# Squares of the difference outputs: from ScalarE to GpSimd, summed by VectorE

**Profile.** How to read it: one execution, slowest core, us unless ns; L and a number is a source line. 1 busy time by engine, 2 the same in 40 slices (tenths; PEclk the granted TensorE clock), 3 DMA queues, 4 the chain that set the end, 5 groups by cost and what they waited for, 6 DMA issues and landing times. The chain is left out here.

```text
span 2394.2 us, 40924 instructions
## 1 busy us (share of the span) xinstructions
PE 2328.6 (97%) x16479; PEld 2154.5 (90%) x16479; DVE 1493.5 (62%) x2403; ACT 1077.1 (45%) x2141; POOL 193.2 (8%) x161
## 2 busy tenths in 40 slices
PE   7999999899999999999999999999999999999999
PEld 6877877799999999999998787778999999999998
DVE  5335567686664865856653564787676668467473
ACT  5533356644442642533345343674444345344252
POOL 1430000100003000000125200010000120000000
PEclk8999999999999999999999999999999999999999
DMA  9324252032235122331341152202222422323222
GB/s 282 111 68 154 90 168 80 22 100 65 72 114 159 54 89 71 89 106 54 91 139 53 51 188 94 68 1 71 80 80 80 157 81 71 106 59 102 66 72 84
DMA packets 246698, 224.03 MB, mean 94 GB/s; under 512 B 6976, under 2 KB 232336, under 8 KB 246000
## 3 DMA queue, kind: packets, MB, share of 16 engines
q1 hardware_dynamic: 242528, 219.25, 29.4%
q0 software_dynamic: 512, 0.66, 0.3%
q10 hardware_dynamic: 3472, 1.52, 0.2%
HBM read 211.70 MB, written 9.70 MB: 92 GB/s over the span
## 5 line engine op out<-in xcount | busy, mean ns | idle before, releaser
L2352 ACT ACTIVATE ring_high<-raw 128x512 fp32r<-128x512 f32 (+1 forms) x278 | 158.2, 609 | 253.0 <-PE ps L2708 146.2
L2496 DVE TENSOR_TENSOR ring_low<-raw,ring_high 128x512 fp32r<-128x512 f32 (+1 forms) x278 | 204.4, 760 | 74.9 <-ACT ring_high L2352 70.7
L2778 PE MATMUL ps<-hH,ring_low 128*128 128x320 f32 x640 | 198.0, 309 | 0.3
L2778 PE MATMUL ps<-hH,ring_high 128*128 128x320 f32 x640 | 197.8, 309 | 0.0
L2778 PE MATMUL ps<-hL,ring_high 128*128 128x320 f32 x640 | 197.8, 309 | 0.0
L359 PE MATMUL ps<-wH,hL 128*128 128x512 f32 (+1 forms) x460 | 177.6, 386 | 5.1 <-DVE wL L874 2.6
L1561 DVE SCALAR_TENSOR_TENSOR xT<-ps,mod,xT 128x512 f32<-128x512 f32 (+1 forms) x128 | 64.0, 545 | 189.4 <-PE ps L2708 189.4
L359 PE MATMUL ps<-wH,hH 128*128 128x512 f32 (+1 forms) x460 | 171.0, 372 | 0.0
L2708 PE MATMUL ps<-gH,ring_low 128*128 128x320 f32 x704 | 160.9, 310 | 0.3 <-DVE xT L1561 0.3
L2708 PE MATMUL ps<-gH,ring_high 128*128 128x320 f32 x704 | 160.4, 309 | 0.0
L2708 PE MATMUL ps<-gL,ring_high 128*128 128x320 f32 x704 | 160.4, 309 | 0.0
(11 more groups left out here) (384 smaller groups left out, 6233.0 us busy)
## 6 DMA issues: line engine op xcount, KB each, us to landing
raw<-in_w_in SPq DMA_DIRECT2D x56, 1024.0 KB, 5.4
raw<-in_w_ffn_in SPq DMA_DIRECT2D x88, 512.0 KB, 5.2
gmod<-in_w_mod SPq DMA_DIRECT2D x16, 1024.0 KB, 5.7
modw<-in_w_mod SPq DMA_DIRECT2D x16, 1024.0 KB, 6.0
raw<-in_w_ffn_out SPq DMA_DIRECT2D x16, 1024.0 KB, 5.5
b_raw<-in_w_branch SPq DMA_DIRECT2D x22, 512.0 KB, 4.2
head_w<-in_w_mod SPq DMA_DIRECT2D x8, 1024.0 KB, 12.6
raw<-in_w_out SPq DMA_DIRECT2D x8, 1024.0 KB, 6.3
```

The lines of the kernel that those rows point to most:

```text
L2352: nc.scalar.activation(ring_block(m.ring_high, b, src.shape[1], src.shape[2]), src, ACT.Copy).then_inc(m.sem("w_high"), 1)
L2496: nc.vector.tensor_tensor(ring_block(m.ring_low, b, nk, cols), src, ring_block(m.ring_high, b, nk, cols).bitcast(F32), ALU.subtract).then_ ...
L2778: last = nc.tensor.matmul(m.ps[:, plan.banks[n, 0][BANK[what]], 0:HALF], w[:, k, :], a[:, k, :], start=(first and k == 0 and q == 0), stop ...
```

**Starting point.**

- median of 3 runs: 2397.18 us (2396.67 to 2400.28)
- span of the profiled execution, on its page (its own device time is not listed): 2394.2 us
- TensorE matmul busy: 2328.6 us, 97%
- VectorE busy: 1493.5 us, 62%
- ScalarE busy: 1077.1 us, 45%
- GpSimd busy: 193.2 us, 8%
- the two attention stages in the span: about 320 to 467 us and 1490 to 1638 us

**Task.**

```python
def diff_block(q, k, v, lam):
    s = jnp.einsum('bqhmd,bshmd->bhmqs', q, k).astype(jnp.float32) * (HEAD_DIM ** -0.5)
    p = jax.nn.softmax(s, axis=-1)
    p = p[:, :, 0] - lam * p[:, :, 1]
    return jnp.einsum('bhqs,bshe->bqhe', p.astype(v.dtype), v)
...
def rms_norm(x, g):
    x32 = x.astype(jnp.float32)
    y = x32 * lax.rsqrt(jnp.mean(x32 * x32, axis=-1, keepdims=True) + EPS)
    return (y * g.astype(jnp.float32)).astype(x.dtype)
...
    d_out = sweep_query_blocks(lambda qb: diff_block(qb, dk_all, dv_all, lam), dq)
    diff_out = (rms_norm(d_out, p['diff_sub_norm'][l]) * (1.0 - lam_init)).reshape(b, n, BRANCH_W)
```

**Change tried.** ScalarE's squares are taken out. GpSimd writes the square of each output with a multiplication of its own, into one buffer that holds four heads of each query tile, and does so before its multiplication by the gain. VectorE adds the squares of a query tile's four heads with one reduction over 4x128 elements to four columns, four steps after the tile's last differential step; for the last latent tile and for the context tile, this is behind the loop, ahead of the stage's last small operations (affine). The new buffer lies at offset 0, in the space of xT, which is written out to memory ahead of the stage and read back after it. The semaphore of the squares is now raised and waited for by GpSimd itself, and waited for by VectorE.

```diff
--- before.py
+++ after.py
@@ -206,7 +206,7 @@
         self.e = at("e", [P, 3, 2 * T], a)
         self.eT = at("eT", [P, 2, 10, P], a + 15360)
         self.a_st = at("a_st", [P, 36, 7], a + 25600)
-        self.o_sq = at("o_sq", [P, 2, P], a + 26624)
+        self.o_sq = at("o_sq", [P, TT, 4, P], 0)
         self.a_q = place("a_q", [P, 4, 16])
 
         self.oH = at("oH", [P, 4, T], x0, F32R)
@@ -1229,6 +1229,7 @@
     o_chunk = {x[2]: c for c, x in enumerate(chunks) if x[2] is not None}
     mod_chunk = {x[3]: c for c, x in enumerate(chunks) if x[3] is not None}
     turn_chunk = {x[6]: c for c, x in enumerate(chunks) if x[6] is not None}
+    last_of = {qt: max(s for s, x in enumerate(steps) if x[1] == qt and x[0] in ("diff", "ctx diff")) for qt in range(TT)}
     squares = [sum({"diff": 1, "ctx diff": 2}.get(k, 0) for k in kind_of[:s]) for s in range(S)]
 
     def freed(c):
@@ -1383,9 +1384,11 @@
         def _(pool):
             for s, (kind, qt, j) in enumerate(steps):
                 if kind in ("diff", "ctx diff"):
+                    pool.wait_ge(*freed(o_chunk[s]))
                     for i in range(1 if kind == "diff" else 2):
+                        o = m.rq[:, 4 + j + i, qt, :]
+                        nc.gpsimd.tensor_tensor(m.o_sq[:, qt, j + i, :], o, o, ALU.mult).then_inc(m.sem("o_squared"), 1)
                         pool.wait_ge(m.sem("o_squared"), squares[s] + i + 1)
-                        o = m.rq[:, 4 + j + i, qt, :]
                         nc.gpsimd.tensor_tensor(o, o, m.subn[:, L, :], ALU.mult).then_inc(m.sem("pool_order"), 1)
 
         @block.scalar
@@ -1421,16 +1424,6 @@
                         ins = nc.scalar.activation(m.rq[:, j, POS[qt], :], bank(c)[:, n * P:(n + 1) * P], ACT.Copy)
                     ins.then_inc(m.sem("chunk_copied_act"), 1)
 
-            def square(s):
-                kind, qt, j = steps[s]
-                act.wait_ge(*freed(o_chunk[s]))
-                for i in range(1 if kind == "diff" else 2):
-                    g, n = (j + i) * TT + qt, squares[s] + i
-                    if n >= 2:
-                        act.wait_ge(m.sem("o_squared"), n - 1)
-                    nc.scalar.activation(m.o_sq[:, n % 2, :], m.rq[:, 4 + j + i, qt, :], ACT.Square,
-                                         accum_out=m.sml[:, g:g + 1]).then_inc(m.sem("o_squared"), 1)
-
             exp(0, 0)
             exp(0, 1)
             for c in first_mods:
@@ -1445,11 +1438,8 @@
                     exp(i + 1, 1)
                 for c in own[1:]:
                     copy(i - 1, c)
-                if i >= 3 and kind_of[i - 3] in ("diff", "ctx diff"):
-                    square(i - 3)
                 if i == (35 if more else 28):
                     next_high(nc, m, act, nxt)
-            square(S - 1)
 
         @block.vector
         def _(dve):
@@ -1511,6 +1501,11 @@
                 ins.then_inc(m.sem("e_ready"), 1)
                 return done
 
+            def sum_squares(qt, last):
+                dve.wait_ge(m.sem("o_squared"), squares[last] + (2 if kind_of[last] == "ctx diff" else 1))
+                order.step(nc.vector.tensor_reduce(m.sml[:, 0:4 * TT].rearrange("p (j t) -> p t j", t=TT)[:, qt, :],
+                                                   m.o_sq[:, qt, :, :], AX.X, ALU.add))
+
             def out(s, src):
                 kind, qt, j = steps[s]
                 if kind == "gqa":
@@ -1544,9 +1539,15 @@
                         if o is not None:
                             ins = out(o, bank(c)[:, n * P:])
                         ins.then_inc(m.sem("chunk_copied_dve"), 1)
+                for qt, last in last_of.items():
+                    if i == last + 4:
+                        sum_squares(qt, last)
                 if i == (36 if more else 30):
                     next_low(nc.vector, m, dve, nxt)
             dve.wait_ge(*freed(max(turn_chunk.values())))
+            for qt, last in last_of.items():
+                if last + 4 >= S + 2:
+                    sum_squares(qt, last)
             order.step(affine(nc, m, dve, order, L, 1))
             if more:
                 order.step(affine(nc, m, dve, order, L + 1, 0))
```

**Outcome.** About level: a run takes 0.17% more time than it did.

The changed kernel takes 2404.08 us (median of 16 runs, 2401.62 to 2407.25), the kernel before 2400.11 us (16 runs, 2396.67 to 2404.25). The ratio is 1.0017, 95% interval 1.001 to 1.0024: 4.1 us slower, 2.4 to 5.8.

A forecast was written before the change was run, and what follows sets the result against it. TensorE was taken to set the pace in the attention stages. Two layers of -1.2, +1.0 and +1.2 us sum to +2.0 us, taking 2397.2 to about 2399 us, range 2395 to 2403.

The forecast's parts named there:

- the squares taken off ScalarE: Attention loop: 20 squares, 6.1 us busy a layer, removed from ScalarE; a fifth credited, about 1.2 us a layer saved.
- the sums on VectorE: Attention loop: three added sums of 512 elements, 0.68 us each; about half of 2.0 us counted, 1.0 us a layer.
- those gaps: TensorE's 13.0 us idle ahead of line 1365's transposes, ended about evenly by VectorE's scaling and ScalarE's two copies.
- 147 us for the stage: The two attention stages where the change acts: about 147 us of each layer, TensorE setting the pace.
- A slowdown beyond 0.2%: Throughout the loop: would need GpSimd's doubled traffic to stretch VectorE's operations; chance of slower 0.16.
- could add a little: Stage's end: one GpSimd multiplication took 2.00 us there; one more in its place might add a little time.
- The longer end of the stage: Stage's end: output, GpSimd chain, last sum and four scalings take 3.0 us, before 1.8; engines meet about 1.2 us later.
- times of 2397.2 become about 2399: Whole kernel: the summed +2.0 us put on a time before of 2397.2 us gives about 2399 us.
- The sum of +2.0 us: Both layers' attention stages: 2 x (-1.2 loop credit + 1.0 VectorE sums + 1.2 longer end) = +2.0 us.

**Why the prediction was right in its mechanism and too low in its number.**

The cause. The change costs time at the end of each attention stage, where the engines meet. The last output's squares, made by ScalarE before while GpSimd multiplied, became a chain on one engine (square, multiply, square on GpSimd) with VectorE's sum and small scalings behind it. From the last output to the next stage's first matmul it took 3.74 us in layer 0 and 3.12 us in layer 1, before 2.14 and 2.15: 2.6 us together. Less 0.25 us gained in the loop, this is 2.3 of the 4.1 us that the change cost. With only the squares of the last latent tile and of the context tile moved to GpSimd, these ends came out at 3.74 and 3.12 us too; with only the first three tiles moved they stayed at 2.14 and 2.15 us.

The loop. The prediction credited 1.2 us a layer for the squares taken off ScalarE and charged 1.0 us for the sums on VectorE, -0.2 us net. The net was right: from the stage's first matmul to its last output the time changed by 0.00 us in layer 0 and -0.25 us in layer 1. TensorE waited 13.0 us ahead of its transposes, before and after, with the same releasers. The prediction had read those gaps as ended about evenly by the two engines; of the 7.4 us with a named releaser ScalarE's copies ended 4.7 and VectorE's scaling 2.7. ScalarE's freed time became waiting of its own, 3.3 us more for VectorE's maximum in layer 0. The two terms by themselves are only borne out roughly: with the eight squares of the last latent and the context tile moved, and no sum added in the loop, the loops were 0.44 and 0.74 us shorter (0.5 by the prediction's credit), and with the twelve of the first three tiles moved, and three sums, they changed by +0.10 and -0.14 us (+0.3 by its terms). The prediction's 147 us for the stage holds for layer 0; in layer 1 it is 136.5 us, which its sum does not use.

A slowdown beyond 0.2%, the prediction said, would need GpSimd's added traffic to stretch VectorE's operations throughout the loop. They were stretched, but little, and none of it reached the loop's length: without the three sums, and without an output that begins at the very end of the stretch, VectorE was busy for 111.8 us of layer 0's loop in place of 110.75, and the loop took 145.62 us both times. Only at the end of layer 0 did the two meet hard, when a GpSimd square that otherwise takes 0.40 us took 2.37 us beside a subtraction of 2.28 us on VectorE. The Trainium skill, SBUF — State Buffer, section "Who interferes with whom", says that a VectorE instruction with two SBUF inputs contends with a GpSimd instruction that reads SBUF; the trace agrees, as the square ended 0.25 us after the subtraction. It set GpSimd's next multiplication 0.41 us behind the start of the last output, and that one had to run ahead of the chain, which makes layer 0's end the longer of the two. The prediction said of it only that it "could add a little".

The longer end of the stage was forecast at 1.2 us a layer and measured at 1.60 and 0.97, 2.57 in place of 2.4. The mechanism was right, the closeness of the sum in part luck: two misses cancelled. Layer 0 had the 0.41 us behind that collision, which the sum left out; layer 1 has two small scalings at its end and not the four that the sum charged to both layers, 0.29 us less.

Where it failed: the predicted 2399 us missed 2404.08 by 5.1, and its range ended at 2403.
- The step "times of 2397.2 become about 2399". The median of three runs, 2397.2 us, was taken as the time before; sixteen runs gave 2400.11 us. That is 2.9 of the 5.1 us; with 2400.1 the same sum would have given 2402.1. Two of the three were among the fastest that this kernel shows, by the luck of a small sample. In fifty later runs of it the time goes with TensorE's granted clock: the fifteen with a mean clock of 0.994 or more took 2396.2 to 2398.7 us, the fourteen with 0.991 or less 2402.6 to 2405.1 us.
- The sum of +2.0 us against the measured +4.1 (2.4 to 5.8). The traces show 2.3 us of it in the ends and the loop. A term was put at nothing without a reason: TensorE's clock behind its idle time. The next stage's first 96 matmuls take 14.0 us at the full clock; before they took 15.4 in both layers, after 16.2 and 15.5, 0.9 us more in this pair of executions. The Trainium skill, TensorE: Matmul & The Clock Gate, section "What's actually happening", names two levels, 1.2 and 2.4 GHz, the lower when the engine has been idle; the traces agree, with granted clocks of 0.50 and 1.00 and none between, and the lower one behind these idle ends.

That the clock costs time here is shown: with TensorE's idle time at the end of both attention stages filled by matmuls that nothing reads, the changed kernel fell to 2399.68 us, with ends of the same length; its ratio to the kernel before went from 1.001 to 1.0024 down to 0.9985 to 1.0005. How much of the change's 4.1 us is the clock is not settled. The changed kernel gained 4.4 us by the filling and the kernel before 1.8 by medians, but the intervals of the two filled kernels' ratios (0.9985 to 1.0005, and 0.998 to 0.9999) overlap; and the kernel with only the first three tiles' squares moved, whose ends are those of before, took 16.1 and 15.5 us for the same 96 matmuls, so the 0.9 us of the one pair is not shown to come from the change. The clocks granted to all the runs say more than one pair: their mean is 0.9912 in the sixteen runs of the changed kernel, none above 0.992, and 0.9925 in the fifty of the kernel before, up to 0.995. A difference of 0.0013 is about 3 us of 2400, an estimate of the most that the clock can have cost, since part of it falls on idle time. So 2.3 us of ends and loop are in the traces; the 1.8 us between them and the measured 4.1 fit the lower clock, but may also lie within the interval of 2.4 to 5.8.

**What to carry to other kernels.**

Work taken off an engine that waits inside a pipelined loop is worth little (here at most 0.74 us of a loop of 134 to 146), and the same work on a chain ahead of the point where all engines meet is paid in full (here 2.6 us): keep the last tile's work spread over engines even where the others' is moved. An idle stretch of the matmul engine can be paid a second time, in slower matmuls behind it. For forecasts within 0.2%, take the base from many runs: three of them lay 2.9 us off here, more than the effect forecast.

**What the runs showed that was not expected.**

- A 128x128 matmul on the float32 constant, with 128 columns, took 9.99 / 44 = 0.227 us, in two records. An estimate of half that made two runs miss their aim.
- GpSimd's square of 128x128 elements took 0.40 us, with the same tile for both inputs; its multiplication of two different tiles 0.45 us where VectorE did not stand in its way.
- TensorE's lower clock can begin after the engine has resumed: in layer 1 of the changed kernel the idle end shows 1.00 and the matmuls behind it 0.89. In the same untouched code at about 1220 us the mean clock was 0.84 over 22 us in one execution and 0.72 over 24 us in another.
